# TensorE multiplies zeros and unit matrices in its waits between W_o and the first expert block; block bounds are read sooner and carried in registers

## Chip, core and metric

The kernel runs on one core of a Trainium2 chip. The metric is the device time in microseconds (us), the median of several executions. A core has five engines with queues of their own: TensorE (PE in the profile, its weight loads PEld), VectorE (DVE), ScalarE (ACT), GpSimd (POOL) and SyncE (SP), which here only starts DMA transfers. They meet through semaphores.

## What is computed

One layer of a diffusion backbone in float32: 256 latent tokens of width 1024, 256 context tokens, neighbourhood attention with 16 heads, then a mixture of 32 experts of which each token takes 4.

```python
h = modulate(rms_norm(x, g0), sh1, sc1)
y = neighbourhood_attention(q, k, v, kc, vc, rpb) @ w_o
x = x + g1 * rms_norm(y, norm_g[1])
h2 = modulate(rms_norm(x, norm_g[2]), sh2, sc2)
# moe(h2): logits = h2 @ w_router + b_router; top 4 of 32; gates = softmax(top 4)
gu = xb @ w_gu[e] + b_gu[e]          # xb: the tokens of expert e
glu = min(gate, 7) * sigmoid(1.702 * min(gate, 7))
y_e = ((clip(up, -7, 7) + 1) * glu) @ w_down[e] + b_down[e]
x = x + g2 * rms_norm(sum of gates * y_e, norm_g[3])
```

The weights of the experts are 32 x 12 MB, most of what the kernel reads.

## The kernel before

**Stages.** Projections and attention run to about 220 us. Then come W_o (L688 for the first of two token tiles, L748 for the second), the two norms on ScalarE and VectorE, and the router: `turn_x1` transposes a tile (L726), `router` multiplies it by W_router (L739). L765 writes zeros into the PSUM banks of the experts' sum. VectorE takes the top 4 (L1312 to L1322), TensorE counts positions (L770 to L774), VectorE selects the tokens of the first block (L1332) and works out the number of blocks before each expert, `first_block` (L1345 to L1353), then the gates (L1356 to L1359). TensorE meanwhile gathers the first block (L785), transposes it (L792) and then waits for the gates; L814 transposes these.

**Blocks.** An expert's tokens come in blocks of 32. Expert e has the blocks `first_block[e]` to `first_block[e + 1]`, at least one. There are 47 blocks in this run. For each block `expert` does: the bias (L837), gate and up with eight weight units (L842), the combination of the block before (L799), transposes (L853, L858), the gather of the next block (L785), and down with four weight units (L874, eight pieces `f`, with the transposes L792 ahead of the fifth). Its loop has register bounds, read from `first_block` by two value loads at the expert's head (L831, L832). Seven experts are written out in an outer loop that runs four times, four more behind it.

**Loads.** An expert's weights are 12 units of 1 MB; 21 places hold them. SyncE starts every unit (L303) in order. A unit of expert e goes into the place of an earlier one and waits until that is used (`wait_unit_used`): units 9 to 11 wait for units 0 to 2 of expert e - 1, units 0 to 8 for units 3 to 11 of expert e - 2, each in that expert's last block. The first loads of expert 1 wait for other things: unit 5 for both tiles' logits (L371), 7 for h2 (L374), 8 for L774 (L377), 6 for `blocks_ready` and `gates_ready` (L380, L381). SyncE's loop over later experts is written out seven experts long as well.

**Order around the change.** Ahead of the first block TensorE waits, in program order, for `gates_ready` (L811), does L814, then waits for `bgu_step` (L817), `bdown_in` (L818) and `blocks_ready` (L819). `bdown_in` counts four loads of b_down that GpSimd starts (L495) once it has written h2 (L491). `blocks_ready` is raised by a small memset behind the gates (L1366); SyncE (L402) and ScalarE (L1078) wait for it too.

Of the kernel before, what the change touches and what calls it, by code (L numbers as in the profile page):

```python
# [21 lines left out]
P = 128  # L22
D = 1024
KC = D // P
SEQ = 256
CTX = 256
TT = SEQ // P
# [9 lines left out]
E = 32  # L37
# [9 lines left out]
BLOCKS = E + TOPK * SEQ // SLOTS  # L47
# [3 lines left out]
UNITS = 12  # L51
# [9 lines left out]
def build(nc, x, c_cols, ctx, w_ada, b_ada_cols, b_ada, norm_cols, norm_g, w_qkv, w_o, rpb,  # L61
          w_router, b_router, w_gu, b_gu, w_down, b_down, out):
    with ExitStack() as stack:
# [434 lines left out]
        def _(pe):  # L498
# [214 lines left out]
            def shift_logits():  # L713
# [5 lines left out]
                    mm = pe.matmul(psum[:, 2, 0:E], sh2T[:, k, :], wr_sb[:, k, :], start=(k == 0), stop=(k == KC - 1))  # L719
                mm.then_inc(shift_ps, 1)  # L720

            def turn_x1(t, h):

                pe.wait_ge(x1a_ready, 2 * t + h + 1)
                for k in range(4):
                    mm = pe.transpose(psum[:, 2 * t + h, k * P:(k + 1) * P],  # L726
                                      scaled[:, t, h * BANK + k * P:h * BANK + (k + 1) * P], ident[:])
                mm.then_inc(x1T_ps, 1)

            def router(t):  # L730

                for k in range(KC):
                    if k == 0:
                        pe.wait_ge(x1T_act, t + 1)
                        if t == 0:
                            pe.wait_ge(x1T_dve, t + 1)
                    if k == 4:
                        pe.wait_ge(x1T_dve, t + 1)
                    mm = pe.matmul(psum[:, t, 0:E], x1T[:, k, t * P:(t + 1) * P], wr_sb[:, k, :],  # L739
                                   start=(k == 0), stop=(k == KC - 1))  # L740
                mm.then_inc(logits_ps, 1)
# [4 lines left out]
            for j in range(PAIRS):  # L746
# [7 lines left out]
                if j == 3:  # L754
                    turn_x1(0, 0)
                    turn_x1(0, 1)
            router(0)
            turn_x1(1, 0)
            turn_x1(1, 1)
            router(1)  # L760
# [5 lines left out]
                                   start=True, stop=True)  # L766
            mm.then_inc(zeroed, 1)

            pe.wait_ge(member_ready, 1)
            pe.matmul(psum[:, 3, 0:E], before, member[:, 0, :], start=True, stop=True)  # L770
            pe.matmul(psum[:, 3, E:2 * E], every, member[:, 0, :], start=True, stop=False)
# [9 lines left out]
            def gather():  # L781

                for t in range(TT):
                    for q in range(PARTS):
                        mm = pe.matmul(xg_at[part_rows(q), :], sel[:, t, :],  # L785
                                       h2[:, t, q * PW:(q + 1) * PW], start=(t == 0), stop=(t == TT - 1))
                mm.then_inc(xg_ps, 1)

            def turn_gathered():

                for c in range(PC):
                    mm = pe.transpose(xgT_at[:, c * P:(c + 1) * P], xg_sb[:, c * P:(c + 1) * P], ident[:])  # L792
                mm.then_inc(xgT_ps, 1)
# [8 lines left out]
                    mm.then_inc(comb_ps, 1)  # L802

            pe.wait_ge(sel_ready, 1)
            pe.wait_ge(h2_ready, TT)
            gather()
            pe.wait_ge(xg_sb_ready, 1)
            turn_gathered()

            pe.wait_ge(gates_ready, 1)  # L811
            for t in range(TT):
# [3 lines left out]
            mm.then_inc(gatesT_ps, 1)  # L816
            pe.wait_ge(bgu_step, 6)  # L817
            pe.wait_ge(bdown_in, 16 * PARTS)  # L818
            pe.wait_ge(blocks_ready, 1)  # L819

            gate_up = psum[:, GATE_UP, :].rearrange("p (b n) -> p b n", b=2)
# [2 lines left out]

                return rows.rearrange("p (b n) -> p b n", b=2)[:, :, q * PW:(q + 1) * PW]

            def expert(e, start):

                unit = [unit_at(start, u) for u in range(UNITS)]  # L830
                g_first = pe.value_load(first_block[0:1, bass.ds(e, 1)], min_val=0, max_val=BLOCKS)  # L831
                g_end = pe.value_load(first_block[0:1, bass.ds(e + 1, 1)], min_val=1, max_val=BLOCKS)  # L832
                with pe.Fori(g_first, g_end) as g:

                    pe.wait_ge(pick_ready, g + 1)
# [29 lines left out]
                    for f in range(KC):  # L865
                        if f == KC // 2:

                            pe.wait_ge(xg_sb_ready, g + 3)
                            turn_gathered()
                        if f % 2 == 0:  # L870
                            pe.wait_ge(unit_in[KC + f // 2], 16 * e + 16)
                        for q in range(PARTS):
                            c0 = (f % 2) * D + q * PW
                            mm = pe.matmul(y_at[part_rows(q), :], hidT[:, f % PC, f // PC, :],  # L874
                                           unit[KC + f // 2][:, c0:c0 + PW], start=(f == 0), stop=(f == KC - 1))
                        if f == KC - 1:
                            mm.then_inc(y_ps, 1)
                        elif f % 2 == 1:
                            mm.then_inc(units_used, 1)
            with pe.Fori(0, E // CYCLE) as i:  # L880
                for r in range(CYCLE):
                    expert(pe.snap(CYCLE * i + r), UNITS * r % PLACES)
            for e in range(E - E % CYCLE, E):
                expert(e, UNITS * e % PLACES)
            total = pe.value_load(first_block[0:1, E:E + 1], min_val=1, max_val=BLOCKS)
            pe.wait_ge(y_ready, total + 1)
            pe.wait_ge(xg_sb_ready, total + 2)
# [216 lines left out]
        def _(dve):  # L1104
# [246 lines left out]
            routed(dve.memset(cum[:, 0:1], 0.0))  # L1351
            routed(dve.tensor_tensor_scan(cum[:, 1:E + 1], one_row, nblk, 0.0, ALU.mult, ALU.add))
            routed(dve.tensor_copy(first_block[:], cum[:]))  # L1353

            dve.wait_ge(top_exp, TT)
            routed(dve.reciprocal(e4r[:], e4s[:]))  # L1356
# [4 lines left out]

            dve.memset(one_row, 1.0).then_inc(units_used, COUNTED)
            dve.memset(nblk, 1.0).then_inc(y_ready, 1)
            dve.wait_ge(gates_ready, 1)
            dve.wait_ge(route_step, steps[0] - 1)
            dve.memset(cum[:, 0:1], 0.0).then_inc(blocks_ready, 1)  # L1366

            half = BLOCKS // 2
            ended = work[0:1, PW:PW + half * E].rearrange("p (n e) -> p n e", n=half)  # L1370
# [95 lines left out]
```

## Time and profile before

| | |
|---|---|
| median of 3 runs | 1241.52 us (1238.94 to 1241.67) |
| the profiled execution | 1239.41 us |
| its span, first to last instruction | 1237.7 us |
| TensorE busy | 1013.2 us (82%) |
| TensorE weight loads | 438.0 us |
| VectorE, ScalarE, GpSimd busy | 273.4, 255.2, 67.5 us |
| moved by DMA | 454.80 MB, mean 367 GB/s |
| mean granted clock of TensorE | 0.896 |
| chain that ended last | PE 32%, DMA 31%, SyncE's queue 23%, issue 6%, DVE 6%, ACT 2% |

The granted clock is the share of full speed that TensorE was allowed. In rows of the timeline `[1.92 <-DVE work L1292]` means that the engine had been idle for 1.92 us and what ended that; `issue` there means that the profile shows nothing that it waited for. One f32 matmul of the program shows as two records, so `x16` are eight matmuls. Times count from the span's start.

### The profile page before, as it was taken

The page shows a single profiled execution, that of the slowest core. Times are in us where ns is not written, and L with a number is a line of the kernel's source. Part 1 is how long each engine was busy: PE and PEld are TensorE (multiplying, and loading weights), DVE is VectorE, ACT ScalarE, POOL GpSimd, SP SyncE. Part 2 cuts the span into 40 slices and gives each one's busy share as a digit, 9 for nine tenths or more (in the row PEclk, how much of TensorE's full clock was granted, in tenths as well). Part 3 has the DMA queues.
Part 4 walks back from the last instruction along what each step waited for, and adds up shares of the span by engine and source line. Part 5 has one row for each costly group of instructions (what it writes and reads, how often), then busy time and mean ns, then how long its engine had stood idle before and what let it go on. Part 6 is the DMA issues. An engine that isn't in the chain of part 4 may idle for free.

```text
span 1237.7 us, 23997 instructions
## 1 busy us (share of the span) xinstructions
PE 1013.2 (82%) x9205; PEld 438.0 (35%) x9206; DVE 273.4 (22%) x691; ACT 255.2 (21%) x489; POOL 67.5 (5%) x96
## 2 busy tenths in 40 slices
PE   6999898989967797899966787787969779767764
PEld 3877654543311243334312231232324224211111
DVE  1587465251100011111100010010111111100002
ACT  2531254222211122122211121121212112111111
POOL 0122036310000000000000000000000000000000
PEclk9999999979977899899988796898979989976787
DMA  9998473779999946699999999999999999999994
GB/s 344 398 370 243 126 293 126 279 299 420 421 421 421 421 196 275 238 418 421 420 421 420 420 420 421 421 420 421 420 420 403 420 421 411 421 421 421 421 421 185
DMA packets 75935, 454.80 MB, mean 367 GB/s; under 512 B 8996, under 2 KB 11044, under 8 KB 26600
## 3 DMA queue, kind: packets, MB, share of 16 engines
q1 hardware_dynamic: 70680, 435.11, 86.4%
q0 software_dynamic: 5168, 18.48, 4.4%
q8 instruction: 61, 1.00, 0.3%
q14 instruction: 26, 0.21, 0.0%
HBM read 452.51 MB, written 1.05 MB: 366 GB/s over the span
## 4 chain that ended last, share of the span: by engine, by line
PE 32%; DMA 31%; SPq 23%; issue 6%; DVE 6%; ACT 2%; POOL 0%; DVEq 0%; ACTq 0%
SPq L303 19%; PE psum L842 14%; DMA warena<-in_w_down 7%; DMA work<-in_w_down 6%; DMA parena<-in_w_down 6%; PE psum L874 6%; DMA warena<-in_w_gu 4%; DMA work<-in_w_gu 2%; DMA work<-in_w_ada 2%; PE psum L671 2%; DMA h<-in_w_ada 2%; PE psum L785 2%; DMA warena<-in_w_qkv 1%; SPq L326 1%; PE psum L643 1%
## 5 line engine op out<-in xcount | busy, mean ns | idle before, releaser
L842 PE MATMUL psum<-warena,work 128*32 128x512 f32 x1776 | 263.5, 703 | 59.5 <-DMA warena<-in_w_gu 53.5
L1403 DVE TENSOR_SCALAR work<-psum 128x256 f32<-128x256 f32 x47 | 20.0, 425 | 674.6 <-PE psum L842 674.6
L842 PE MATMUL psum<-parena,work 128*32 128x512 f32 x984 | 140.4, 671 | 20.5 <-DMA parena<-in_w_gu 20.5
L842 PEld LDWEIGHTS psum<-warena,work 128*32 128x32 f32 x1776 | 54.7, 118 | 236.3 <-DMA warena<-in_w_gu 135.9
L1083 ACT ACTIVATE work<-work 128x256 f32<-128x256 f32 x47 | 19.6, 417 | 514.5 <-DVE work L1403 514.5
L874 PE MATMUL psum<-warena,work 128*32 128x256 f32 x1600 | 99.6, 381 | 18.5 <-DMA warena<-in_w_down 18.4
L874 PE MATMUL psum<-parena,work 128*32 128x256 f32 x1008 | 63.8, 385 | 9.6 <-DMA parena<-in_w_down 9.6
L842 PEld LDWEIGHTS psum<-parena,work 128*32 128x32 f32 x984 | 30.1, 115 | 114.9 <-DMA parena<-in_w_gu 65.6
L874 PEld LDWEIGHTS psum<-warena,work 128*32 128x32 f32 x1600 | 48.3, 110 | 56.5 <-DMA warena<-in_w_down 25.0
L799 PE MATMUL psum<-work 32*128 32x256 f32 x768 | 61.4, 438 | 0.6 <-ACT work L1092 0.6
L1083 ACT ACT_TABLE_LOAD x47 | 60.3, 1283 | 1.3 <-issue 0.5
L799 PEld LDWEIGHTS psum<-work 32*128 32x128 f32 x768 | 38.1, 203 | 49.7 <-issue 47.8
L785 PE MATMUL psum<-h,work 128*32 128x256 f32 x768 | 52.5, 392 | 0.8 <-DVE work L1332 0.8
L837 PE MATMUL psum<-bgu,pick 96*32 96x512 bf16 x188 | 20.7, 426 | 39.1 <-issue 39.1
L842 PE MATMUL psum<-work 128*32 128x512 f32 x248 | 38.7, 723 | 15.1 <-DMA work<-in_w_gu 15.1
L1332 DVE TENSOR_SCALAR work<-slot_no,pos 128x32 f32 (+1 forms) x96 | 18.6, 239 | 137.1 <-issue 131.3
L874 PEld LDWEIGHTS psum<-parena,work 128*32 128x32 f32 x1008 | 30.8, 110 | 34.1 <-DMA parena<-in_w_down 14.4
L1092 ACT COPY work<-psum 128x256 f32<-128x256 f32 x47 | 17.5, 372 | 112.7 <-PE psum L874 112.7
L858 PE MATMUL psum<-ident,work 128*128 128x128 f32 x94 | 23.6, 333 | 19.3 <-DVE work L1408 19.3
L1088 ACT COPY work<-psum 128x512 f32<-128x512 f32 x47 | 27.5, 585 | 31.2 <-PE psum L785 31.2
L1085 ACT COPY work<-psum 128x256 f32<-128x256 f32 x47 | 17.5, 372 | 73.4 <-PE psum L858 73.4
L1090 ACT COPY work<-psum 128x256 f32<-128x256 f32 x47 | 17.5, 373 | 70.0 <-PE psum L792 70.0
(212 smaller groups left out, 1061.6 us busy)
## 6 DMA issues: line engine op xcount, KB each, us to landing
warena<-in_w_gu SPq DMA_DIRECT2D x144, 1024.0 KB, 26.5
parena<-in_w_gu SPq DMA_DIRECT2D x89, 1024.0 KB, 26.0
warena<-in_w_down SPq DMA_DIRECT2D x76, 1024.0 KB, 25.8
parena<-in_w_down SPq DMA_DIRECT2D x39, 1024.0 KB, 26.4
work<-in_w_gu SPq DMA_DIRECT2D x23, 1024.0 KB, 27.1
work<-in_w_down SPq DMA_DIRECT2D x13, 1024.0 KB, 26.6
warena<-in_w_ada SPq DMA_DIRECT2D x16, 512.0 KB, 11.9
warena<-in_w_qkv SPq DMA_DIRECT2D x4, 2048.0 KB, 32.1
```

The source lines that it names most:

```text
L303: sp.dma_start(dst, src).then_inc(unit_in[u], 16)
L671: mm = pe.matmul(psum[:, j, :], lhsT, rhs, start=(k == 0 and i == 0), stop=(k == KC - 1 and i == 2))
L785: mm = pe.matmul(xg_at[part_rows(q), :], sel[:, t, :], h2[:, t, q * PW:(q + 1) * PW], start=(t == 0), stop=(t == TT - 1))
L799: mm = pe.matmul(moe_acc(t)[:, q, :], selT[part_rows(q), t * P:(t + 1) * P], y_sb[part_rows(q), :], start=False, stop=last, skip_group_che ...
L837: pe.matmul(gate_up[part_rows(q)], pick[:], gate_and_up(bgu3, q), start=True, stop=False)
L842: mm = pe.matmul(gate_up[part_rows(q)], xgT[:, k % PC, k // PC, :], gate_and_up(unit[k], q), start=False, stop=(k == KC - 1))
L858: mm = pe.transpose(hidT_at[:, c * P:(c + 1) * P], hid_sb[:, c:PW:PC], ident[:])
L874: mm = pe.matmul(y_at[part_rows(q), :], hidT[:, f % PC, f // PC, :], unit[KC + f // 2][:, c0:c0 + PW], start=(f == 0), stop=(f == KC - 1))
L1083: act.activation(sig_sb, gate_sb, ACT.Sigmoid, scale=ALPHA).then_inc(sig_ready, 1)
L1088: act.copy(xg_selT, xg_selT_at).then_inc(xg_sb_ready, 1)
L1332: ins = dve.tensor_scalar(sel[:, t, :], slot_no[:, bass.ds(j0 + 1, SLOTS)], pos[:, t, bass.ds(e, 1)], None, ALU.is_equal)
L1403: dve.tensor_scalar(gate_sb, psum[:, GATE_UP, 0:PW], LIMIT, None, ALU.min).then_inc(swiglu, 1)
```

## The change

- Two helpers: `zero(times)` multiplies bf16 zeros by ones, 256 columns wide, into PSUM banks 4 and 5; `turn_unit(times)` multiplies the unit matrix by itself in f32 into the bank of gate and up. Nobody reads either.
- `zero(14)` stands between the first tile's router and the second tile's transposes, behind a wait for `res_step` 2 (VectorE has read banks 4 and 5). `zero(5)` stands behind L765. `turn_unit` runs 4 times ahead of the wait for `sel_ready`, 2 times between L785 and the wait for the gathered rows, 3 times behind L792.
- `blocks_ready` is raised right behind `first_block`, ahead of the gates. TensorE waits for it ahead of `gates_ready` and reads `first_block[1]` there into a register.
- The bounds of an expert come from registers. The end of the next expert is read inside each block, behind the fifth piece of L874, and handed over at the expert's end. The last expert reads none.

```diff
+            def zero(times):
+                for i in range(times):
+                    pe.matmul(psum[:, 4 + i % 2, 0:2 * P], nothing, every[:].unsqueeze(1).to_broadcast([P, 2, P]),
+                              start=True, stop=True)
+            def turn_unit(times):
+                for i in range(times):
+                    pe.matmul(psum[:, GATE_UP, 0:P], ident[:], ident[:], start=True, stop=True)
...
             router(0)
+            pe.wait_ge(res_step, TT)
+            zero(14)
             turn_x1(1, 0)
...
             mm.then_inc(zeroed, 1)
+            zero(5)
             pe.wait_ge(member_ready, 1)
...
+            turn_unit(4)
             pe.wait_ge(sel_ready, 1)
             pe.wait_ge(h2_ready, TT)
             gather()
+            turn_unit(2)
             pe.wait_ge(xg_sb_ready, 1)
             turn_gathered()
+            turn_unit(3)
+            pe.wait_ge(blocks_ready, 1)
+            this_first, this_end = pe.alloc_register("this_first"), pe.alloc_register("this_end")
+            pe.reg_mov(this_first, 0)
+            pe.reg_mov(this_end, pe.value_load(first_block[0:1, 1:2], min_val=1, max_val=BLOCKS))
             pe.wait_ge(gates_ready, 1)
...
             pe.wait_ge(bdown_in, 16 * PARTS)
-            pe.wait_ge(blocks_ready, 1)
...
-                g_first = pe.value_load(first_block[0:1, bass.ds(e, 1)], min_val=0, max_val=BLOCKS)
-                g_end = pe.value_load(first_block[0:1, bass.ds(e + 1, 1)], min_val=1, max_val=BLOCKS)
+                g_first = pe.snap(this_first, min_val=0, max_val=BLOCKS)
+                g_end = pe.snap(this_end, min_val=1, max_val=BLOCKS)
...
                         elif f % 2 == 1:
                             mm.then_inc(units_used, 1)
+                        if f == KC // 2 and not last:
+                            pe.reg_mov(next_end, pe.value_load(first_block[0:1, bass.ds(e + 2, 1)],
+                                                               min_val=1, max_val=BLOCKS))
+                if not last:
+                    pe.reg_mov(this_first, this_end)
+                    pe.reg_mov(this_end, next_end)
...
             routed(dve.tensor_copy(first_block[:], cum[:]))
+            dve.wait_ge(route_step, steps[0] - 1)
+            dve.memset(cum[:, 0:1], 0.0).then_inc(blocks_ready, 1)
...
-            dve.wait_ge(gates_ready, 1)
-            dve.wait_ge(route_step, steps[0] - 1)
-            dve.memset(cum[:, 0:1], 0.0).then_inc(blocks_ready, 1)
```

## Rows read from the trace of the kernel before

**Rows 1.** Windows by stage: us, each engine's busy time (count), clock, DMA share, GB/s

```profile
250.00:265.00 15.00, 10.76 (x77) 6.12 (x80) 11.47 (x38) 3.77 (x10) 4.35 (x5) 0.50 0.74 276
265.00:275.00 10.00, 9.52 (x100) 3.48 (x96) 2.90 (x10) 0.79 (x2) 0.00 (x0) 0.95 0.86 323
275.00:445.00 170.00, 139.86 (x1454) 48.77 (x1450) 22.97 (x76) 29.83 (x52) 0.00 (x0) 0.88 1.01 421
...
445.00:515.00 70.00, 59.06 (x676) 24.61 (x668) 10.99 (x36) 12.73 (x24) 0.00 (x0) 0.93 0.48 196
530.00:935.00 405.00, 326.70 (x3412) 120.31 (x3408) 54.92 (x180) 68.27 (x121) 0.00 (x0) 0.89 1.01 421
935.00:950.00 15.00, 14.13 (x174) 5.99 (x170) 2.75 (x9) 3.51 (x7) 0.00 (x0) 1.00 0.95 379
950.00:1215.00 265.00, 202.83 (x1940) 65.25 (x1932) 31.77 (x104) 37.83 (x67) 0.00 (x0) 0.85 1.01 420
```

**Rows 2.** Timeline of SyncE's queue: start, us, line, transfer, count

```profile
252.90 0.33 SPq L303 DMA_DIRECT2D parena<-in_w_gu  x1
...
265.23 2.55 SPq L303 DMA_DIRECT2D warena<-in_w_down  x3
...
515.40 2.05 SPq L303 DMA_DIRECT2D warena<-in_w_down  x3
524.53 0.34 SPq L303 DMA_DIRECT2D warena<-in_w_gu  x1
...
934.64 2.05 SPq L303 DMA_DIRECT2D warena<-in_w_down  x3
```

**Rows 3.** Windows, same columns as rows 1, during the second tile's router

```profile
249.00:253.00 4.00, 4.00 (x21) 3.69 (x19) 1.33 (x6) 1.68 (x3) 3.62 (x3) 0.50 0.00 0
```

**Rows 4.** Timeline from W_o's end to the first block

```profile
244.13 1.87 PE L739 MATMUL psum<-parena 128*128 128x32 f32 x16
...
247.92 1.45 PE L726 MATMUL psum<-ident,work 128*128 128x128 f32 x8 [1.92 <-DVE work L1292]
...
249.25 3.62 PE L739 MATMUL psum<-parena 128*128 128x32 f32 x16
...
252.68 1.90 PE L765 MATMUL psum<-work 128*128 128x256 bf16 x8
...
259.13 0.59 DVE L1359 TENSOR_REDUCE gates<-parena 128x64 f32<-128x256 f32 x1
...
259.78 1.08 PE L814 MATMUL psum<-ident,gates 128*32 128x128 f32 x16 [0.35 <-DVE gates L1359]
...
262.83 0.12 PEld L837 LDWEIGHTS psum<-bgu,pick 96*32 96x32 bf16 x4 [2.43 <-issue]
```

**Rows 5.** The line of GpSimd's b_down loads

```profile
L495 POOL DMA_DIRECT2D work<-in_b_down x4: 496/503/550, 252.6 to 254.1; - x4
...
DMA to landing us min/median/max: 3.4/5.8/6.5
```

**Rows 6.** Timeline of TensorE at heads of experts and of blocks

```profile
397.10 0.59 PEld L874 LDWEIGHTS psum<-warena,work 128*32 128x32 f32 x16 [1.89 <-DMA warena<-in_w_down]
399.03 0.11 PEld L837 LDWEIGHTS psum<-bgu,pick 96*32 96x32 bf16 x4 [1.34 <-issue]
...
427.56 0.59 PEld L874 LDWEIGHTS psum<-work 128*32 128x32 f32 x16 [1.89 <-DMA work<-in_w_down]
428.23 0.12 PEld L837 LDWEIGHTS psum<-bgu,pick 96*32 96x32 bf16 x4
...
442.70 0.12 PEld L837 LDWEIGHTS psum<-bgu,pick 96*32 96x32 bf16 x4
...
493.27 0.62 PE L837 MATMUL psum<-bgu,pick 96*32 96x512 bf16 x4 [6.75 <-issue]
...
513.95 0.40 PE L837 MATMUL psum<-bgu,pick 96*32 96x512 bf16 x4
...
528.98 0.40 PE L837 MATMUL psum<-bgu,pick 96*32 96x512 bf16 x4 [0.38 <-issue]
```

More of the change, by code:

```diff
@@ L826, in gate_and_up, with expert @@
                 return rows.rearrange("p (b n) -> p b n", b=2)[:, :, q * PW:(q + 1) * PW]
-            def expert(e, start):
+            next_end = pe.alloc_register("next_end")
+            def expert(e, start, last=False):
                 unit = [unit_at(start, u) for u in range(UNITS)]
-                g_first = pe.value_load(first_block[0:1, bass.ds(e, 1)], min_val=0, max_val=BLOCKS)
-                g_end = pe.value_load(first_block[0:1, bass.ds(e + 1, 1)], min_val=1, max_val=BLOCKS)
+                g_first = pe.snap(this_first, min_val=0, max_val=BLOCKS)
+                g_end = pe.snap(this_end, min_val=1, max_val=BLOCKS)
                 with pe.Fori(g_first, g_end) as g:
@@ L883, in _ @@
             for e in range(E - E % CYCLE, E):
-                expert(e, UNITS * e % PLACES)
+                expert(e, UNITS * e % PLACES, last=(e == E - 1))
             total = pe.value_load(first_block[0:1, E:E + 1], min_val=1, max_val=BLOCKS)
```

## Prediction

> **What bounds the kernel now.** I read the windows by stage first [rows 1], because the expert weights are most of what this kernel moves. The reader is to see that the DMA engines are the bound in three long stages: 275 to 445 us at 421 GB/s, 530 to 935 at 421, 950 to 1215 at 420. In these, a faster TensorE buys nothing. In between lie holes: 250 to 265 (276 GB/s), 265 to 275 (323), 445 to 515 (196), 935 to 950 (379). The end moves only by what a hole loses or gains, since the bytes behind it stay the same. So each part of the change is asked one question: does it shorten a hole?
>
> Then SyncE's issues [rows 2] say who closes each hole. The first ends with the loads at 265.23, the first that wait for a unit of expert 0 to be used by L842; the long one ends at 515.40, with the first use of a unit in the last block of an expert with two blocks; the one at 935 ends in the same way at 934.64. Behind 515.40 come only three loads (3 MB, 7.5 us at 421 GB/s), then nothing until 524.53, on SyncE's own side: its unrolled loop goes back there. That small hole is none of this change's.
>
> Last, TensorE's and VectorE's timeline ahead of the first block [rows 4] and the rows of the b_down loads [rows 5]. TensorE sits idle for 1.92 us until 247.92, the granted clock is 0.50 from 249 to 253 and in all of 250 to 265 [rows 1, 3], the router's sixteen pieces take 3.62 us where those of the first tile take 1.87 [rows 4], the gates are done at 259.13 + 0.59 = 259.72, L814 ends at 260.86, and the first weight load of L837 stands at 262.83. The page puts the last stretch down to nothing. But in program order TensorE waits there for `bdown_in`, and the last of four small loads, issued at 254.1, has up to 6.5 us to land: 260.6. **That wait ends within 0.3 us of L814.** It hangs on GpSimd's work, which no part of the change moves.
>
> **The change part by part.**
>
> *Zeros ahead of the second tile's router.* Fourteen bf16 matmuls of 256 columns. Eight of that form (L765) take 1.90 us at half clock [rows 4], 0.24 each, so 0.12 at full and 1.7 us in all; they fit the hole of 1.92. I take it that the clock then holds over the router: its pieces go from 3.62 to 1.87, -1.75 us for the logits (0 if the fall had come late anyway; -1.75 at most). All of VectorE's chain and the gates move with it, to 258.1 with the memset that now stands in it (0.1 us, an estimate). At half clock the zeros would end 1.4 us late and eat most of this.
>
> *Zeros (5) behind L765 and `turn_unit` 4, 2 and 3.* A unit product should be two pieces of 128 f32 columns; L726's pieces have as many columns, eight in 1.45 us with a wait among them [rows 4], so 0.18 each at most. Four products are then at most 1.4 us in the wait for `sel_ready`, two at most 0.7 in that for the gathered rows, three at most 1.1 ahead of the gates. Were all of it on the path, it would be 0 to 1 us; it costs nothing as long as b_down, 2 us later, is the cover.
>
> *What is late next.* With the gates at 258.1, L814 ends near 258.7, and TensorE then stands still for b_down until 260.7. So the 1.75 us of the router and the 0.5 of L814 end in a new wait. Their cover is that wait; without it they would count. The idle stretch of some 3 us also lets the clock fall again: before, 1.92 us idle and a router of narrow matmuls were enough [rows 4]. The first block's L842 then runs slow for about as long as before.
>
> The row says 3.4 to 6.5 us for a b_down load of 32 KB beside the expert loads. The Trainium skill (DMA: Bandwidth & Descriptors, Anatomy of one DMA — SWDGE (gpsimd) path) fits 2.0 us and bytes over 436e3 for one such DMA; by that the last would be there near 256.7, this wait would not exist, and the sum would be that of rival 1. The trace disagrees here, with 5.8 us as the median.
>
> *Bounds of the first block read early, carried in registers.* The cost of the two value loads at an expert's head is the difference of two pairs [rows 6]: from the last weight loads of L874 to those of L837 it is 399.03 - 397.10 = 1.93 us with them, 428.23 - 427.56 = 0.67 without, so 1.26 for both, 0.63 each. In their place stand four register moves; I take 0.2 us for them (no row; 0 to 0.4). Saved: 1.05 us of the sequencer. At block 0 the loads stand behind the wait for b_down, so all of it counts: L837 at 261.8 instead of 262.83. The use of the first unit, and with it the load at 265.23, comes 1.05 us sooner, and some 0.15 more where the slow stretch ends sooner: **-1.2 us** (bounds: 0 if b_down lands 1.2 later behind expert loads that now start 1.75 sooner; -4.1 if it doesn't bind, rival 1). The early value load and its wait for `blocks_ready` stand ahead of `gates_ready`; what queues behind them is only L814, and 0.63 us fit before the gates.
>
> *The same at every later expert.* At DMA-bound heads it is worth nothing. Between 428.23 and 515.40 TensorE is the bound: five blocks of one expert at 442.70 - 428.23 = 14.47 us each, then the loop goes back and L837 waits 6.75 us [rows 6]. The two value loads stand behind that jump, in line: **-1.05 us** (0 to -1.26). The same jump ahead of 934.64 pulls that issue 1.05 us forward against the DMA queue. The hole at 935 to 950 is 15 x (1 - 379/421) = 1.5 us, so of 1.05 I take **-1.0** (0 to -1.5).
>
> The Trainium skill (Runtime: NRT & Kernel Launch, Instruction fetch mechanics) says that a taken branch to a page not at hand forces its fetch before execution goes on. If the value loads overlapped that fetch, this term would be 0 and the sum that of rival 2.
>
> *A value load inside each block* (behind the fifth of eight pieces of L874). It runs every block: 0.63 us of the sequencer while the array has work queued. How much is queued: a head with both value loads in a TensorE-bound stretch costs 528.98 - 513.95 - 14.47 = 0.56 us [rows 6] of the 1.26, so at least 0.70 is hidden. 0.63 is less than 0.70: **0 us**. Bounds: 0 to +0.63 for each of the five blocks that count, +3.2.
>
> *SyncE and VectorE.* SyncE's wait for unit 6 asks for `gates_ready` too and so moves with the gates; the loads from 252.90 on start 1.75 us sooner, which only leaves a longer hole ahead of the first freed unit. ScalarE's value load comes sooner, hidden.
>
> Sum: -1.2 - 1.05 - 1.0 = **-3.2 us**. The profiled execution took 1239.41 (span 1237.7), so 1236.2 for it; it lies 2.1 below the median of the three runs, 1241.52, against which the forecast is **1238.3**.
>
> **The rivals.**
> 1. *b_down isn't the bound.* Then L837 follows the gates at about 259.0, L842 runs at full clock, and the first unit is used near 260.3. The loads that wait for it meet a queue that isn't empty, so the DMA engines gain the earlier start (1.75) and all of the hole after it, 10 x (1 - 323/421) = 2.3 [rows 1]: -4.1. With the rest: -6.2, 1235.3. For it: the page calls the gap an issue gap. Against: 254.1 + 6.5 is too near to 260.86. Chance 0.15.
> 2. *Only block 0 gains;* the jump swallows its value loads, and the 935 hole stays. -1.2, 1240.3. For it: 6.75 us are mostly something other than value loads. Chance 0.20.
> 3. *b_down lands later,* as it shares the DMA engines with expert loads that now lie ahead of it (3.4 us for the first, 6.5 for the last). The start gains nothing, the jumps do: -2.05, 1239.5. Chance 0.13.
> 4. *Slower: the value load inside the block stalls the array.* If it waits for the array to drain, it costs its 0.63 and about 0.5 of refilling, 1.1 a block. The five blocks to 515.40 give +5.5, three blocks ahead of 934.64 some +2.3 more, less the -2.25 of start and jump: +5.5, 1247.0. It decides from 0.45 us a block on, where it eats what the jump and the start give. Against: the 0.70 hidden at the heads. Chance 0.07.
>
> **How the numbers follow.** The forecast has 0.45. About 0.3% (3.7 us) is what a measurement of this kernel can tell from no change. Faster by more: all of rival 1 and 0.23 of the forecast's 0.45, as its sum lies 0.5 short of that line: 0.38. Slower: rival 4 and 0.01 for a mixture, 0.08. Within: 0.54. The range takes in the forecast's own bounds, rival 1 on the near side and rivals 2 and 3 on the far one: 1234.0 to 1242.5; rival 4 is left out.
>
> **What would show it.** In the profile after: router(1) near 1.9 us and the logits at 251; L814 ending near 258.7 and then 2 to 3 us of idle time ahead of L837, with b_down's landing at 260 to 261.5; L837 at 261.8; the clock at 0.5 over part of block 0; the issue that was at 265.23 at 264; the head at 528.98 only 14.5 us after its predecessor; the idle time after the jump 5.7 instead of 6.75; blocks within an expert still 14.47 apart. A step of 15 us there makes rival 4 right; L837 at 259 makes rival 1 right.

## The result, and the profile after it

The changed kernel takes 1231.02 us (median of 5 runs, 1230.52 to 1234.37), the kernel before 1240.96 on the same chip (median of 5, 1238.94 to 1241.67). The ratio is 0.9924, with a 95% interval of 0.9912 to 0.9937: faster by 0.8%. The forecast was 1238.3, with a range of 1234.0 to 1242.5, and the time lies 3 us below its lower end. The profiled execution took 1231.02, with a span of 1229.2 where it was 1237.7: 8.5 us less, where the sum of the steps was 3.2.

Line numbers have moved: L739 is now L750, L726 is L737, L765 is L779, L814 is L837, L837 is L861, L842 is L866, L874 is L898, L799 is L814, L1359 is L1392. The zeros are L725, the unit products L731.

The windows by stage, as in [rows 1]:

```profile
250.00:265.00 15.00, 10.74 (x107) 7.26 (x110) 12.22 (x38) 4.61 (x11) 5.12 (x6) 0.93 0.76 286
265.00:275.00 10.00, 9.52 (x100) 3.58 (x96) 2.75 (x9) 1.06 (x3) 0.00 (x0) 0.94 0.98 389
275.00:445.00 170.00, 135.93 (x1462) 50.12 (x1458) 22.95 (x76) 29.56 (x52) 0.00 (x0) 0.92 1.01 421
...
935.00:950.00 15.00, 14.53 (x182) 6.22 (x178) 2.75 (x9) 3.75 (x7) 0.00 (x0) 1.00 1.02 422
1010.00:1025.00 15.00, 14.53 (x182) 6.24 (x178) 2.75 (x9) 3.40 (x6) 0.00 (x0) 1.00 0.89 362
1025.00:1210.00 185.00, 140.48 (x1233) 42.47 (x1226) 20.97 (x68) 24.23 (x43) 0.00 (x0) 0.79 1.01 420
```

The DMA-bound stages are as full as before (421, 420 GB/s). The first hole is shorter (286 and 389 GB/s where [rows 1] has 276 and 323), the one at 935 us is gone (422 where it was 379), and there is a new one at 1010 to 1025 (362; before, these 15 us ran at 423).

What carries most of the following is one comparison. Since the bytes are the same in both kernels, I took from the records of SyncE's DMA queue the time at which it has moved so many MB, and subtracted that of before. This "flow difference" stands still in a DMA-bound stage (to about 0.1 us) and steps at a hole, so each step is what that hole won or lost. The "jump" is TensorE's way back to the head of its loop over the experts:

| MB moved by SyncE's queue | place | flow difference, us | step |
|---|---|---|---|
| 60 | behind the first block | -1.92 | start -1.9 |
| 139 | ahead of the jump at 485 us | -1.84 | |
| 150 | behind it | -6.92 | **jump -5.1** |
| 300 | DMA-bound | -7.18 | -0.3 |
| 330 | behind the hole at 935 us | -8.52 | -1.3 |
| 370 | behind the hole at 1010 us | -7.17 | +1.35 |
| 430 | DMA-bound | -7.14 | |
| end | | -8.47 | tail -1.3 |

The start, the timeline from the end of W_o, to hold against [rows 4]:

```profile
246.69 1.69 PE L725 MATMUL psum<-work 128*128 128x256 bf16 x14
248.77 1.32 PE L737 MATMUL psum<-ident,work 128*128 128x128 f32 x8 [0.39 <-DVE work L1323]
250.10 1.97 PE L750 MATMUL psum<-parena 128*128 128x32 f32 x16
...
259.11 0.64 PE L837 MATMUL psum<-ident,gates 128*32 128x128 f32 x16 [0.83 <-DVE gates L1392]
262.27 0.40 PE L861 MATMUL psum<-bgu,pick 96*32 96x512 bf16 x4 [2.51 <-DMA work<-in_b_down]
262.49 5.31 PE L866 MATMUL psum<-warena,work 128*32 128x512 f32 x32
```

The zeros fill the hole (1.69 us, 0.39 of waiting left of 1.92), the router takes 1.97 us instead of 3.62, and the gates are transposed at full clock (0.64 us instead of 1.08). TensorE then stands idle for 2.51 us, and now the row itself names the load of b_down as what ended it. What it does next, the first L866, takes 5.31 us where the same pieces at full clock take 3.6. The b_down loads take as long as in [rows 5]:

```profile
DMA to landing us min/median/max: 5.5/6.1/6.8
```

Every time here has to be read from the end of W_o, at 245.15 in this execution and at 244.29 in the one before; the 0.86 us are not of this change. From there, the last b_down load lands at +16.64 (before +16.38), the first bias matmul starts at +17.12 (before +18.55), and the first load that waits for a unit of expert 0 is issued at +18.98 (before +20.94). It is this one of SyncE's rows, which stands for 265.23 in [rows 2]; behind it are those that stand for 515.40, 524.53 and 934.64:

```profile
264.13 3.21 SPq L303 DMA_DIRECT2D warena<-in_w_down  x3
...
508.45 2.05 SPq L303 DMA_DIRECT2D warena<-in_w_down  x3
517.56 0.34 SPq L303 DMA_DIRECT2D warena<-in_w_gu  x1
...
921.91 2.05 SPq L303 DMA_DIRECT2D warena<-in_w_down  x3
```

The jump. First the kernel before, in rows that were not shown yet, then the changed one; both are the timeline of TensorE behind the idle time that the loop's way back costs (6.75 us in [rows 6]):

```profile
493.67 1.92 PE L842 MATMUL psum<-warena,work 128*32 128x512 f32 x4
497.94 4.97 PE L842 MATMUL psum<-warena,work 128*32 128x512 f32 x26 [2.35 <-issue]
```

```profile
490.16 0.62 PE L861 MATMUL psum<-bgu,pick 96*32 96x512 bf16 x4 [5.43 <-issue]
490.55 5.79 PE L866 MATMUL psum<-warena,work 128*32 128x512 f32 x32
496.18 3.60 PE L866 MATMUL psum<-parena,work 128*32 128x512 f32 x32
...
506.99 0.40 PE L861 MATMUL psum<-bgu,pick 96*32 96x512 bf16 x4
```

The kernel before waited **twice**: 6.75 us ahead of the bias matmuls, and 2.35 us more behind the first four matmuls of L842, with nothing to wait for that the profile shows. In the changed kernel the first wait is 5.43 us, and the second isn't there. The windows over the same place show the second half of it, the clock (before, then after):

```profile
494.00:497.00 3.00, 1.59 (x4) 0.00 (x0) 0.00 (x0) 0.00 (x0) 0.00 (x0) 0.50 1.00 412
497.00:500.00 3.00, 2.06 (x12) 0.69 (x15) 0.00 (x0) 0.00 (x0) 0.00 (x0) 0.50 1.01 421
500.00:503.00 3.00, 3.00 (x24) 0.92 (x20) 0.00 (x0) 0.00 (x0) 0.00 (x0) 0.74 1.03 423
```

```profile
491.00:494.00 3.00, 3.00 (x20) 0.60 (x16) 0.00 (x0) 0.00 (x0) 0.00 (x0) 0.50 1.04 429
494.00:497.00 3.00, 3.00 (x28) 0.81 (x24) 0.00 (x0) 0.00 (x0) 0.00 (x0) 0.84 0.98 407
497.00:500.00 3.00, 3.00 (x32) 0.88 (x28) 0.14 (x1) 0.00 (x0) 0.00 (x0) 1.00 1.02 423
```

The granted clock is back at full speed by 497 us, where before it was still at half in 497 to 500. From one bias matmul to the next, the step across the jump went from 21.41 to 20.08 us, and the step behind it from 20.68 to 16.84. The second of these, 3.8 us, stands in no term of the forecast.

Behind the jump the heads of blocks lie 14.48 us apart, also where the kernel before took 15.03 between 513.95 and 528.98 [rows 6]:

```profile
521.25 0.12 PEld L861 LDWEIGHTS psum<-bgu,pick 96*32 96x32 bf16 x4
...
535.73 0.12 PEld L861 LDWEIGHTS psum<-bgu,pick 96*32 96x32 bf16 x4
```

And the tail, the last combination of before and of after:

```profile
1224.50 2.09 PE L799 MATMUL psum<-work 32*128 32x256 f32 x16 [0.57 <-ACT work L1092]
```

```profile
1216.96 1.15 PE L814 MATMUL psum<-work 32*128 32x256 f32 x16 [0.57 <-ACT work L1123]
```

It ran at half clock in one execution and at full in the other, 0.94 us of the 1.3 that the tail gave. It isn't the change: the traces of `e3_pad` and `e7_bdown_nofill` below, neither with a zero or a unit product, have 1.15 us too, and that of `e1_bounds_only` has 2.09 like the kernel before, though its TensorE program is the one of `e7_bdown_nofill`.

### The profile page after: what moved, and what is told of

Its sections match the earlier page's. It is cut to its first block, busy times and chain, and to the rows that moved or that the text cites. A ratio compares the mean times of both kernels' runs of the same rounds, so it can differ in the third digit from the quotient of the medians.

```text
span 1229.2 us, 24078 instructions
## 1 busy us (share of the span) xinstructions
PE 1011.2 (82%) x9242; PEld 437.4 (36%) x9243; DVE 273.5 (22%) x691; ACT 255.1 (21%) x489; POOL 67.5 (5%) x96
## 3 DMA queue, kind: packets, MB, share of 16 engines
HBM read 452.51 MB, written 1.05 MB: 369 GB/s over the span
## 4 chain that ended last, share of the span: by engine, by line
DMA 34%; PE 29%; SPq 24%; issue 5%; DVE 5%; ACT 2%; POOL 1%; DVEq 0%; ACTq 0%; POOLq 0%
SPq L303 20%; PE psum L866 12%; DMA warena<-in_w_gu 9%; DMA work<-in_w_down 7%; DMA parena<-in_w_down 7%; PE psum L898 6%; DMA warena<-in_w_down 4%; DMA work<-in_w_ada 2%; DMA work<-in_w_gu 2%; PE psum L671 2%; DMA h<-in_w_ada 2%; DMA warena<-in_w_qkv 1%; SPq L326 1%; PE psum L800 1%; PE psum L643 1%
## 5 line engine op out<-in xcount | busy, mean ns | idle before, releaser
L866 PE MATMUL psum<-warena,work 128*32 128x512 f32 x1776 | 257.2, 697 | 64.9 <-DMA warena<-in_w_gu 64.8
L866 PE MATMUL psum<-parena,work 128*32 128x512 f32 x984 | 140.6, 680 | 33.0 <-DMA parena<-in_w_gu 32.9
L866 PEld LDWEIGHTS psum<-warena,work 128*32 128x32 f32 x1776 | 53.7, 119 | 242.7 <-DMA warena<-in_w_gu 150.6
L898 PE MATMUL psum<-warena,work 128*32 128x256 f32 x1600 | 102.2, 384 | 18.4 <-DMA warena<-in_w_down 16.3
L866 PEld LDWEIGHTS psum<-parena,work 128*32 128x32 f32 x984 | 28.7, 115 | 130.5 <-DMA parena<-in_w_gu 82.0
L898 PE MATMUL psum<-parena,work 128*32 128x256 f32 x1008 | 65.9, 389 | 7.8 <-DMA parena<-in_w_down 6.3
L898 PEld LDWEIGHTS psum<-warena,work 128*32 128x32 f32 x1600 | 47.9, 110 | 59.4 <-DMA warena<-in_w_down 23.6
L814 PE MATMUL psum<-work 32*128 32x256 f32 x768 | 61.6, 439 | 0.6 <-ACT work L1123 0.6
L814 PEld LDWEIGHTS psum<-work 32*128 32x128 f32 x768 | 38.2, 204 | 49.9 <-issue 48.0
L866 PE MATMUL psum<-work 128*32 128x512 f32 x248 | 38.5, 719 | 15.3 <-DMA work<-in_w_gu 15.3
L898 PEld LDWEIGHTS psum<-parena,work 128*32 128x32 f32 x1008 | 30.6, 111 | 34.1 <-DMA parena<-in_w_down 11.1
L861 PE MATMUL psum<-bgu,pick 96*32 96x512 bf16 x188 | 20.5, 417 | 18.8 <-issue 16.3
```

Of the source, the lines that this page charges most:

```text
L814: mm = pe.matmul(moe_acc(t)[:, q, :], selT[part_rows(q), t * P:(t + 1) * P], y_sb[part_rows(q), :], start=False, stop=last, skip_group_che ...
L861: pe.matmul(gate_up[part_rows(q)], pick[:], gate_and_up(bgu3, q), start=True, stop=False)
L866: mm = pe.matmul(gate_up[part_rows(q)], xgT[:, k % PC, k // PC, :], gate_and_up(unit[k], q), start=False, stop=(k == KC - 1))
```

## The experiments

The question was the jump: why 5.1 us instead of 1.05? The theory that I formed from the rows above: where the second wait lies, or whether it exists, is set by the **place of the loop's head in TensorE's instruction stream**, not by what the change does. The queue of the instructions (q8 on the page) moved 61 packets and 1.00 MB before, 16 KB each, and 58 after:

```profile
q8 instruction: 61, 1.00, 0.3%
```

```profile
q8 instruction: 58, 0.95, 0.3%
```

**The two halves of the change.** `e1_bounds_only` is the kernel before with the registers and the early `blocks_ready`, without any zero or unit product (head at 2481); `e2_fills_only` has only those products (head at 2550).

```diff
 e1_bounds_only, against the changed kernel
-            pe.wait_ge(res_step, TT)
-            zero(14)
...
-            zero(5)
...
-            turn_unit(4)
...
-            turn_unit(2)
...
-            turn_unit(3)
```

> The kernel before with the bounds in registers and the early blocks_ready, without the zeros and unit products. The changed kernel gained some 5 us at one place, the first pass of the expert loop back to its head (block 11 to block 13): 1.3 us of the wait ahead of the bias matmul (6.75 to 5.43), and the rest because a second wait, 2.35 us inside the gate and up matmuls behind it, was gone and the clock rose sooner. Theory A (place of the loop head in the program): the second wait is the fetch of the next 16 KB of instructions; it shows when few instructions lie between the loop head and that border. The head stands at instruction 2476 before, 2554 in the changed kernel, 2481 here, so the wait stays: first wait 5.4 us, second about 2, step of the block behind the jump 20 to 21 us; time about 1237.5. Theory B (the two value loads at the head cause it): the second wait is gone, step 16.8 us, time 1232 or less.

```diff
 e2_fills_only, against the kernel before
+            pe.wait_ge(res_step, TT)
+            zero(14)
...
+            zero(5)
...
+            turn_unit(4)
...
+            turn_unit(2)
...
+            turn_unit(3)
```

> The kernel before with only the zeros and unit products; bounds are read at each expert's head as before. These are 74 instructions more ahead of the expert loop, whose head moves from 2476 to 2550. Theory A (place of the loop head): first wait at the jump 6.7 us as before, second wait gone, step of the block behind the jump about 17 us instead of 20.7; time about 1236.5. Theory B (value loads): both waits as before, step 20.7, time 1240 to 1241, since the first block waits for b_down anyway. In both, the first bias matmul stands where it stood before, within 0.5 us of 262.8, with b_down as the wait ahead.

Bounds only: 1237.90 us (10 runs) beside 1239.94, ratio 0.9981 (0.9966 to 0.9995), 2.0 us. Fills only: 1236.18 (10 runs), ratio 0.9969 (0.9957 to 0.9981), 3.8 us. The jump in both, timeline of TensorE, e1 and then e2:

```profile
490.40 0.62 PE L855 MATMUL psum<-bgu,pick 96*32 96x512 bf16 x4 [5.29 <-issue]
490.80 1.92 PE L860 MATMUL psum<-warena,work 128*32 128x512 f32 x6
495.95 4.93 PE L860 MATMUL psum<-warena,work 128*32 128x512 f32 x25 [3.23 <-issue]
```

```profile
494.58 0.62 PE L856 MATMUL psum<-bgu,pick 96*32 96x512 bf16 x4 [6.70 <-issue]
494.98 6.07 PE L861 MATMUL psum<-warena,work 128*32 128x512 f32 x32
500.88 2.32 PE L861 MATMUL psum<-parena,work 128*32 128x512 f32 x20
```

The two waits come apart cleanly. The registers shorten the first (5.29 for 6.75) and leave the second, which gets longer (3.23 for 2.35) and comes two records of matmuls later. The fills leave the first (6.70) and take away the second, though not one of them runs in the loop. At the start it is the other way round: with the bounds alone, the first bias matmul comes at +16.85 behind W_o, 0.27 us sooner than in the changed kernel (+17.12); with the fills alone it comes at +19.39, later than before (+18.55). TensorE idles 4.91 us ahead of it: 2.7 until b_down lands at +17.17, and 2.2 more, as before, for the two value loads behind that.

**The place alone.** `e3_pad` is the kernel before with 128 instructions added at the start of TensorE's program. They hold 256 waits, two in each, for values that are long reached. The head lies at 2604.

```diff
             zero_bank(7)
+            for i in range(256):
+                pe.wait_ge(const_ready, 1 + i % 8)
```

> The kernel before, unchanged but for 128 instructions more (waits that are always met) at the start of TensorE's program, while it waits for the first weights. The loop head moves from 2476 to 2604 and nothing else changes. Theory A (place of the loop head): second wait behind the jump gone, step about 17 us instead of 20.7, time about 1236.5. Theory B: step 20.7, time 1241. If the padding itself delays the start, both times are up to 1 us higher.

1239.64 us (10 runs, 1237.25 to 1245.66), ratio 1.000 (0.9981 to 1.0018): no gain in the sum. The padding has a price of its own, which I had expected at 1 us at most: TensorE's first idle stretch grows from 3.66 to 12.83 us, W_o ends at 248.88, 4.6 us later, and the flow difference is +4.01 at 139 MB. Then it falls to -0.64 at 150 MB: **4.65 us won at the jump, by instructions that do nothing.**

```profile
497.31 0.62 PE L839 MATMUL psum<-bgu,pick 96*32 96x512 bf16 x4 [6.72 <-issue]
497.70 4.86 PE L844 MATMUL psum<-warena,work 128*32 128x512 f32 x32
502.39 3.60 PE L844 MATMUL psum<-parena,work 128*32 128x512 f32 x32
```

The first wait is that of before (6.72), the second is gone. Since the price of the padding hid this in the total, I made the edit smaller and put it on the bounds alone: `e9_bounds_pad`, 62 padding instructions (124 waits), head at 2543, beside the changed kernel on the same chip, `e10_changed_again`.

```diff
 e9_bounds_pad, against e1_bounds_only
             zero_bank(7)
+            for i in range(124):
+                pe.wait_ge(const_ready, 1 + i % 8)
```

> The bounds-only kernel (1237.9, loop head at 2481, second wait behind the jump 3.2 us, step of that block 21.5) with 62 instructions more at the start of TensorE's program, waits that are always met, in its 3.7 us of idle time there. The loop head moves to 2543, near where the changed kernel has it, and no zero and no unit matrix is multiplied. If the fills brought the end forward by their number of instructions: no second wait, step 16.5 to 17, time 1232, within 1 us of the changed kernel on the same chip. If they brought it forward by the clock or the router: 1237 as before.

> The changed kernel as it is, on the same chip as the run with the bounds and the padding, to compare the two. Both theories: 1231 to 1232, step of the block behind the jump 16.8.

```profile
491.67 0.62 PE L857 MATMUL psum<-bgu,pick 96*32 96x512 bf16 x4 [5.32 <-issue]
492.06 4.81 PE L862 MATMUL psum<-warena,work 128*32 128x512 f32 x32
```

Bounds and padding, without a single zero: 1234.30 us (6 runs, 1231.57 to 1237.74), ratio 0.9950 (0.9933 to 0.9967). The changed kernel: 1233.31 (6 runs), ratio 0.9928 (0.9908 to 0.9948). Both waits are as in the changed kernel (5.32, and no second one). This padding cost nothing that the trace shows: TensorE is idle 5.67 us at the start for the 3.66 of before, but the piece that begins at 48.83 there begins at 48.79 here. So most of the gain is there without TensorE multiplying a zero: 6.9 us of 7.9 by the medians, 0.50% of 0.72% by the ratios. The packets of the instruction queue fit this. In the kernel before, two of them lie at 488.99 and 495.44 us, and TensorE goes on at 497.94, behind the second; in the changed kernel they lie at 487.28 and 493.69, as far apart, and TensorE works right through the second. That the wait is for this packet is inferred from these times; that it goes with the place is what e3 and e9 show.

| kernel | head | first wait | second wait | step across | step behind | won at the jump (139 to 150 MB) |
|---|---|---|---|---|---|---|
| before | 2476 | 6.75 | 2.35 | 21.41 | 20.68 | |
| e1 bounds | 2481 | 5.29 | 3.23 | 19.95 | 21.51 | 0.6 |
| e2 fills | 2550 | 6.70 | none | 21.35 | 17.11 | 3.4 |
| e3 padding | 2604 | 6.72 | none | 21.38 | 15.90 | 4.65 |
| e9 bounds, padding | 2543 | 5.32 | none | 19.97 | 15.85 | 6.1 |
| changed | 2555 | 5.43 | none | 20.08 | 16.84 | 5.1 |
| changed, e10 | 2555 | 5.24 | none | 19.89 | 17.27 | 4.6 |

The first wait goes by the value loads alone (1.3 to 1.5 us in each pair), the second by the place alone. The loop jumps back twice more, and both jumps agree: near 700 us the second wait is 1.56 in the kernel before and 3.27 in e1, near 912 us it is 1.80 and 3.03, and e2, e3, e9 and the changed kernel have none at either. At 912 us, before and then e1:

```profile
916.58 5.57 PE L842 MATMUL psum<-warena,work 128*32 128x512 f32 x26 [1.80 <-issue]
```

```profile
914.14 5.75 PE L860 MATMUL psum<-warena,work 128*32 128x512 f32 x25 [3.03 <-issue]
```

The place of the border can be counted. In the kernel before, the last record ahead of the second wait is the fifth weight load of L842:

```profile
493.38 0.47 PEld L842 LDWEIGHTS psum<-warena,work 128*32 128x32 f32 x5
```

That is instruction 2505 of its program. In e1 it is the sixth matmul of L860, and that is instruction 2505 of its program. Both stop short of 2506, at all three jumps, though their heads differ by five: 2506 lies 30 behind the one head and 25 behind the other. In the kernels without a second wait the head is 37 to 98 beyond it.

**No jump at all.** `e5_unrolled_pe` writes TensorE's loop over the experts out; `e6_unrolled_both` does so with SyncE's as well.

```diff
-            with pe.Fori(0, E // CYCLE) as i:
-                for r in range(CYCLE):
-                    expert(pe.snap(CYCLE * i + r), UNITS * r % PLACES)
-            for e in range(E - E % CYCLE, E):
+            for e in range(E):
                 expert(e, UNITS * e % PLACES, last=(e == E - 1))
...
 SyncE, in e6_unrolled_both only
-            rounds = (E - 2) // CYCLE
-            with sp.Fori(0, rounds) as i:
-                for r in range(2, CYCLE + 2):
-                    load_expert(sp.snap(CYCLE * i + r), UNITS * r % PLACES, range(UNITS))
-            for e in range(CYCLE * rounds + 2, E):
+            for e in range(2, E):
                 load_expert(e, UNITS * e % PLACES, range(UNITS))
```

> The changed kernel with TensorE's outer loop over experts written out, all 32 experts one behind the other (the loops over an expert's blocks stay). No jump back to the loop head remains. Theory: the first wait behind each jump (5.4 us at the one that sets the end) is the fetch at the jump, so it goes, with some 1.2 us of slow clock behind it; the heads cost 14.47 us steps there too. Time 1231 - 6.6 = 1224.4. Rival: the program, now twice as long, is fetched slower than it runs, and new waits of 2 us appear at 16 KB borders; then 1228 to 1235.

> The same with SyncE's loop over experts written out as well. In the changed kernel SyncE issues nothing for 9 us behind its own jump (508.45 to 517.56), and the DMA engines then run dry for some 1.7 us. Theory: that hole goes; where the queue was full at SyncE's other jumps nothing changes. 1224.4 - 1.7 = 1222.7. Rival: the hole only moves to the next place where TensorE frees places too late (1010 to 1025 in the changed kernel); then as without it, 1224.4.

```profile
483.11 1.93 PE L898 MATMUL psum<-work 128*32 128x256 f32 x32
484.86 0.40 PE L861 MATMUL psum<-bgu,pick 96*32 96x512 bf16 x4
485.08 3.62 PE L866 MATMUL psum<-warena,work 128*32 128x512 f32 x32
```

e5: 1225.49 us (4 runs, 1221.56 to 1229.36), ratio 0.9891 (0.9853 to 0.9930). The rows show no gap and full clock (3.62 us), every step is 14.47, and 13.0 us are won at the jump where the change won 5.1. No new wait for instructions appears in the straight program. SyncE's own gap is still there in e5, and gone in e6:

```profile
500.79 2.05 SPq L303 DMA_DIRECT2D warena<-in_w_down  x3
509.93 0.34 SPq L303 DMA_DIRECT2D warena<-in_w_gu  x1
```

```profile
500.54 2.04 SPq L303 DMA_DIRECT2D warena<-in_w_down  x3
503.99 0.33 SPq L303 DMA_DIRECT2D warena<-in_w_gu  x1
```

9.1 us between two issues become 3.5, and e6 takes 1222.41 (4 runs), ratio 0.9873 (0.9840 to 0.9906). That is 3 us below e5 by the medians, with intervals that overlap. Both include the change.

**b_down out of the way.** The forecast lets the zeros' gain end in the wait for b_down. `e4_bdown_sync` has SyncE issue these four loads, where it waits for the normed activations anyway, instead of GpSimd. `e7_bdown_nofill` is the same on the bounds alone.

```diff
 SyncE, behind its wait for h2_ready ahead of unit 7
                     sp.wait_ge(h2_ready, TT)
+                    for q in range(PARTS):
+                        sp.dma_start(y_sb[q * E:(q + 1) * E, :], b_down[0][:, q * PW:(q + 1) * PW]).then_inc(bdown_in, 16)
...
 GpSimd
-            pool.wait_ge(h2_ready, TT)
-            for q in range(PARTS):
-                pool.dma_start(y_sb[q * E:(q + 1) * E, :], b_down[0][:, q * PW:(q + 1) * PW]).then_inc(bdown_in, 16)
```

> The changed kernel with the four b_down loads started by SyncE right behind its wait for h2 (ahead of expert 1's unit 7) instead of by GpSimd. Theory: b_down is what the first block waits for; in the changed kernel L814's successor ends near 259.8 and the bias matmul stands at 262.27 behind b_down. Here b_down lands near 257 and the bias matmul stands near 260.4, at full clock, so that the first unit is used some 3 us sooner. The DMA hole left there is 1.8 us, so 1229.3. Rival: the gap is instruction fetch or another issue cost; then it stays at 262.3 and the time at 1231.

> Bounds in registers and early blocks_ready, b_down loaded by SyncE, without any zeros and unit products. It tells what the fills are worth once b_down isn't waited for. The fetch wait behind the jump is back here (loop head at 2481), so it is to be read against the run with the bounds only (1237.9), and at the first block against the run of the changed kernel with b_down from SyncE. If the fills keep the clock and shorten the path: the bias matmul stands 2 us later behind the end of W_o than with them (19 instead of 17 us) and block 0 takes 1.3 us longer, time about 1237.9. If they are worth nothing: 17 us as with them, and 1236.

```profile
255.06 1.72 SPq L376 DMA_DIRECT2D work<-in_b_down  x4
...
260.97 0.64 PE L836 MATMUL psum<-ident,gates 128*32 128x128 f32 x16 [0.82 <-DVE gates L1391]
261.54 0.40 PE L860 MATMUL psum<-bgu,pick 96*32 96x512 bf16 x4
261.76 3.61 PE L865 MATMUL psum<-warena,work 128*32 128x512 f32 x32
```

In e4 the last b_down load lands at +13.02 behind W_o (in the changed kernel +16.64, before +16.38). The bias matmul follows the gates with no wait, at +14.53, the first block runs at full clock (3.61 us), and the first load that waits for a unit is issued at +15.97. Without the fills (e7) the bias matmul comes at +16.93 and that issue at +19.35. So once b_down is not the cover, the fills bring them forward by 2.4 and 3.4 us. In the total nothing of it can be seen: e4 takes 1231.72 (5 runs), ratio 0.9925 (0.9900 to 0.9950), the same as the changed kernel; I had expected 1229.3. Counted from the end of W_o, its flow difference at 60 MB of weights (b_down's 0.13 MB, which are in this queue now, left out) is -0.83 - 2.72 = -3.55, where the changed kernel has -1.92 - 0.86 = -2.8; but W_o ended 2.72 us later than before in this execution, for which I have no cause. e7 takes 1238.99 (10 runs), ratio 0.9986 (0.9969 to 1.0002), with its head at 2481 and the second wait in place.

**All of it.** `e8_all` has both loops written out, b_down by SyncE, and the change.

> The changed kernel with both loops written out and b_down loaded by SyncE. Theory: b_down from SyncE was worth nothing to the end (1231.72 against 1231.02), since the loads ahead of the first freed unit start later for it; so as without it, 1222.7. If the end of the hole at 265 us counts now: 1222.

1220.43 us (4 runs, 1219.97 to 1222.88), ratio 0.9852 (0.9824 to 0.9880): 20.0 us below the kernel before, of which the change as made has 9.9. It is the fastest version that I ran.

## Why the forecast was wrong, step by step

**Where it failed.** The step is "The same at every later expert", with its term for the jump, -1.05 us (0 to -1.26). The term's mechanism holds, and it is too small: the first wait fell by 1.32 us in the changed kernel and by 1.46 in e1, somewhat beyond the bound of 1.26; why it is beyond was not tested. What was missing is the second wait behind it, 2.35 us of idle time and 1.5 us of longer half clock, and it had nothing to do with the value loads. Its row was in the trace of before, at 497.94, four matmuls behind the row that I read. I read the wait in front of the head and stopped there. Even with the row, the instruction count was needed to see that an edit elsewhere could remove it: the 28 fills stood in the forecast with no effect at the jump, and their 74 instructions won 3.4 us there (e2). The Trainium skill (Runtime: NRT & Kernel Launch, Instruction fetch mechanics) says that the instruction memory is refilled in 16 KiB blocks of 256 instructions with purely sequential prefetch; the 16 KB packets of q8 and the count to 2506 agree with it. I had weighed only its sentence on the taken branch, for rival 2.

**The router.** Forecast 1.87 us, measured 1.97; the clock held up to the wait for b_down. Right. The zeros took 1.69 us (1.7).

**What is late next.** Right: idle 2.51 us ahead of L861 (2 to 3 forecast), b_down landing at +16.64 behind W_o. Its time on the clock, 261.78, lies 0.3 beyond the stretch I gave only because W_o ended 0.86 later. The clock fell to half over part of the first block. The bias matmul, forecast at 261.8, came at 262.27, or 261.4 without those 0.86 us.

**The start, -1.2.** Measured -1.9 by the flow. The two value loads and the wait of `blocks_ready` cost more at block 0 than at a head: between b_down's landing and the first bias matmul lay 18.55 - 16.38 = 2.17 us before and 0.52 in e1, so 1.65 for the 1.05 I took (or 1.5, as L814 ended 0.19 behind b_down before). Of the rest some comes from the clock (first L866 in 5.31 us). The bias matmul gained 1.43, the first issue 1.96. The flow of the changed kernel is another 1.1 ahead of e1 when both are counted from W_o; which part of the fills does that was not isolated.

**The value load inside each block, 0 us.** Right: heads 14.48 apart, so rival 4 falls. Its price, had it been exposed, was not measured, and no row stood behind the 0.5 us of refilling in rival 4. The stretch from 428.23 holds four blocks of one expert and the first of the next, not five of one; no term changes by that.

**The hole at 935 us, -1.0.** Measured -1.3, near the forecast by luck. The value loads at the jump ahead of it were to bring it, but e1, which has that part of the change, won 0.3 there, and e2 and e3, which read the bounds as before, won 1.4 each. It is the second wait again, gone from the jump near 912 us in e2 and e3 and still 3.03 us long in e1. And it was given back at 1010 us (+1.35), where an expert's load now waits, so the sum over both is 0. I had asked each hole whether it shortens, not whether time won in one opens the next.

**The rivals.** *b_down isn't the bound*: it fell, as the page names that wait; in e4, where it was made true, the start gave 3.55 us from the end of W_o, as against the 4.1 it was priced at, though no shorter total. (The sentence on the page's fit has the last landing near 256.7; from 254.1 with the stated figures it is 256.2. Nothing else used it.) *Only block 0 gains*: it fell with the first wait at the jump, 5.43 instead of 6.75. *b_down lands later*: 0.26 us later in the changed kernel, so it took little; with the fills alone 0.8 later, and the first bias matmul came 0.84 later there. That the expert loads ahead of it do this is likely, and was not isolated.

**The tail, -1.3.** Not foreseen, and mostly the clock of one execution. Of the 8.5 us between the two profiled executions it is no gain of the change.

**What stays open.** That the border is one between two fetched pieces, and that TensorE waits for the second of them, is inferred from the packets' size and times. Why the second wait is longer in e1 than before. Why W_o ends at 244.3 to 247.0 us in the various kernels without padding. And what the fills are worth apart from their place: between e9 and the changed kernel lies 1.0 us by the medians of the same chip, and the intervals overlap (0.9933 to 0.9967, 0.9908 to 0.9948).

## What to carry to other kernels

When a loop's way back stands on the path, read on past the first idle row behind it: the engine may wait a second time, some matmuls later, for the rest of its instructions, and any edit ahead of the loop, even one that does no work, can remove that wait or bring it back. So before crediting an edit with a gain, make the run that has its instruction count and not its work. Where the program can be written out, that removes the question: here it won 13.0 us at the jump, where the change won 5.1, though writing out was run only together with the change.

## What the runs showed of the hardware that I had not expected

- At the first jump of TensorE's long loop the engine was idle 5.2 to 5.4 us, or 6.7 to 6.8 with two value loads behind it, then at half clock (1.2 GHz) for some microseconds; without the second wait the step behind it took 15.85 to 17.3 us instead of 14.47. Written out, all of it is 0.
- The second wait was 2.35 us with 30 instructions from the head to instruction 2506 and 3.23 with 25, and absent with the head 37 to 98 behind it.
- Waits that are met at once took time at TensorE's start: its first idle stretch was 12.83 us with 128 instructions that hold 256 of them, 5.67 with 62 that hold 124, and 3.66 with none. The 62 were made up for by 48.8 us; with the 128, W_o ended 4.6 us later.
- SyncE's way back shows as 9.1 us between two issues; written out, 3.5.
- Four loads of 32 KB issued by GpSimd landed in 5.5 to 6.8 us beside the expert loads in the changed kernel (3.4 to 6.5 before). Issued by SyncE they landed in 3.6 to 4.0 us, and the last was there 3.6 us sooner behind W_o (+13.02 for +16.64).
